# Up projection of a gated FFN: the second pair of weight tiles by seven half-width products in eight of eleven iterations

**Profiler page.** How to read it: one execution, slowest core, us unless ns; L and a number is a source line. 1 busy time by engine, 2 the same in 40 slices (tenths; PEclk the granted TensorE clock), 3 DMA queues, 4 the chain that set the end, 5 groups by cost and what they waited for, 6 DMA issues and landing times.

```text
span 848.8 us, 13049 instructions
## 1 busy us (share of the span) xinstructions
PE 840.5 (99%) x4397; PEld 719.8 (85%) x4397; DVE 582.2 (69%) x1147; ACT 447.6 (53%) x826; POOL 391.5 (46%) x524
## 2 busy tenths in 40 slices
PE   8999999999999999999999999999999999999997
PEld 7888888888888888999998899888888888888885
DVE  6677787788766768966543466555555555799895
ACT  6566666877666654534452435444333344455562
POOL 5454434343433446986776326555555555000002
PEclk9999999999999999999999999999999999999999
DMA  7541223322222222343337533333333333245484
GB/s 224 159 125 51 74 76 96 92 81 80 82 81 81 63 59 66 112 128 109 88 119 249 153 125 116 119 108 107 110 108 113 117 117 117 80 163 195 157 283 156
DMA packets 137624, 100.66 MB, mean 119 GB/s; under 512 B 7431, under 2 KB 122063, under 8 KB 137572
## 3 DMA queue, kind: packets, MB, share of 16 engines
q1 hardware_dynamic: 136666, 96.81, 37.0%
q10 hardware_dynamic: 906, 3.20, 1.1%
HBM read 91.81 MB, written 8.17 MB: 118 GB/s over the span
## 4 chain that ended last, share of the span: by engine, by line
PE 96%; DVE 1%; DMA 1%; POOL 0%; ACT 0%; issue 0%; DVEq 0%; SPq 0%
PE banks L1979 27%; PE banks L1981 27%; PE banks L1980 27%; PE banks L2155 2%; PE banks L2064 2%; PE banks L2063 2%; PE banks L2394 1%; PE banks L2392 1%; PE banks L2393 1%; PE banks L2127 1%; PE banks L2134 1%; DMA scratch<-in_x_dram 1%; PE banks L2118 1%; PE banks L2256 1%; PE banks L2255 1%; PE banks L2254 1%
## 5 line engine op out<-in xcount | busy, mean ns | idle before, releaser
L781 POOL TENSOR_TENSOR ring_lo<-ring_raw,ring_hi 128x256 fp32r<-128x256 f32 x412 | 318.2, 805 | 288.6 <-ACT ring_hi L919 288.4
L1979 PE MATMUL banks<-u_hi,ring_hi 128*128 128x512 f32 (+1 forms) x720 | 277.2, 385 | 0.5 <-POOL ring_lo L805 0.5
L1981 PE MATMUL banks<-u_hi,ring_lo 128*128 128x512 f32 (+1 forms) x720 | 272.3, 378 | 0.0
L1980 PE MATMUL banks<-u_lo,ring_hi 128*128 128x512 f32 (+1 forms) x720 | 271.9, 378 | 0.0
L1981 PEld LDWEIGHTS banks<-u_hi,ring_lo 128*128 128x128 f32 x720 | 135.4, 188 | 25.7
L1979 PEld LDWEIGHTS banks<-u_hi,ring_hi 128*128 128x128 f32 x720 | 135.5, 188 | 24.4 <-DVE u_lo L1376 0.8
L1980 PEld LDWEIGHTS banks<-u_lo,ring_hi 128*128 128x128 f32 x720 | 135.7, 188 | 23.4
L1818 DVE SCALAR_TENSOR_TENSOR wide<-banks,cols,wide 128x511 f32<-128x511 f32 x88 | 65.8, 748 | 97.0 <-ACT wide L1260 91.4
L919 ACT CAST ring_hi<-ring_raw 128x1024 fp32r<-128x1024 f32 x104 | 108.2, 1042 | 28.9 <-PE banks L1981 24.3
L1260 ACT ACTIVATE wide<-banks,cols 128x512 f32<-128x512 f32 x44 | 34.3, 779 | 98.0 <-PE banks L1981 98.0
L788 POOL TENSOR_SCALAR norm_ms<-norm_ss 128x1 f32<-128x1 f32 x15 | 5.8, 387 | 139.2 <-ACT pages L929 139.2
(11 more groups left out here) (278 smaller groups left out, 1570.0 us busy)
## 6 DMA issues: line engine op xcount, KB each, us to landing
ring_raw<-in_w_ffn_up_dram SPq DMA_DIRECT2D x88, 256.0 KB, 3.2
ring_raw<-in_w_in_dram SPq DMA_DIRECT2D x60, 256.0 KB, 3.4
ring_raw<-in_w_ffn_down_dram SPq DMA_DIRECT2D x55, 256.0 KB, 3.1
ring_raw<-in_w_gate_dram SPq DMA_DIRECT2D x48, 256.0 KB, 3.1
ring_raw<-in_w_out_dram SPq DMA_DIRECT2D x16, 256.0 KB, 2.9
second_tokens<-wide SPq DMA_DIRECT2D x10, 384.0 KB, 3.8
scratch<-second_tokens SPq DMA_DIRECT2D x10, 384.0 KB, 3.7
scratch<-in_x_dram SPq DMA_DIRECT2D x4, 512.0 KB, 5.5
```

Source lines behind the costliest of these rows:

```text
L781: last = pool.tensor_tensor(wlo[:, r, c], raw[:, r, c], whi[:, r, c].bitcast(F32), ALU.subtract)
L1979: pe.matmul(out, lhs_hi, rhs_hi, start=start, stop=False)
L1980: pe.matmul(out, lhs_hi, rhs_lo, start=False, stop=False)
L1981: return pe.matmul(out, lhs_lo, rhs_hi, start=False, stop=stop)
```

**Old kernel.**

- time, median of 3: 850.45 us (850.3 to 850.5)
- profiled execution, span: 848.8 us
- PE busy: 840.5 us (99%)
- VectorE (DVE) busy: 582.2 us (69%)
- ScalarE (ACT) busy: 447.6 us (53%)
- GpSimd (POOL) busy: 391.5 us (46%)
- chain that ended last: PE 96%, DVE 1%, DMA 1%

**Reference program.**

```python
def conv_ffn(u, w_up, conv_w, conv_b, w_down):          # u 512x1024, D_FF = 2816, all float32
    h = u @ w_up                                        # 512 x 5632
    h = lax.conv_general_dilated(h, conv_w[:, None, :], window_strides=(1,), padding=((CONV_W - 1, 0),), ...,
                                 feature_group_count=2 * D_FF) + conv_b      # 3 taps along the tokens
    gate, up = jnp.split(h, 2, axis=-1)
    return (jax.nn.gelu(gate, approximate=True) * up) @ w_down
```

**Patch.** In iterations 2 to 9 the second pair of tiles (gate and up of the second block) is computed as a 2 by 2 block product, with the contraction cut in two halves and the tokens in two halves, by seven products of 4 contraction steps and 256 tokens. VectorE forms four combinations of the weight quarters per iteration and, once, four of the tokens; ScalarE casts their high parts, VectorE subtracts two of the low parts of the weight forms and GpSimd the other two. ScalarE copies partial sums out of PSUM bank 4, and VectorE adds two result halves from banks 4 and 5. The pages for the new forms come from the split tokens: those of iterations 0 to 3 are stored to DRAM and loaded back ahead of the down projection. The Fori loops of the stage are unrolled.

```diff
+SEVEN_UP = range(2, 10)
+SPLIT_PG = (0, 4, 8, 12, 16, 0, 4, 8, 12, 28, 24)
+TOKEN_PG = (32, 36, 40, 20, 16, 0, 4, 8, 12, 28, 24)
+N_SPILLED = 4
+T_FORM_PG = 24
+W_BANK, E_BANK, GATE_BANK, UP_BANK = 4, 5, 2, 3
...
+        def up_form(q):
+            if q == 1:
+                return whi[:, UP_SLOT[1], 0:512], wlo[:, UP_SLOT[1], 0:512], scratch[:, 0, :]
+            if q == 4:
+                return pages[:, 22, :], pages[:, 23, :], scratch[:, 2, :]
+            pg = W_FORM_PG + 2 * (q - 2)
+            return pages[:, pg, :], pages[:, pg + 1, :], scratch[:, 1, :] if q == 2 else up_raw(1, 0)
+        def t_form(q, ks):
+            pg, c = T_FORM_PG + 4 * (q - 1), ks.start // 2
+            if ks.stop - ks.start == 2:
+                return [pages[:, pg + i, :].rearrange("p (k n) -> p k n", k=2) for i in (c, 2 + c)]
+            return [pages[:, pg + i, 256 * (ks.start % 2):256 * (ks.start % 2) + 256].unsqueeze(1) for i in (c, 2 + c)]
+        fifth_copy, u2_copy = v_feat[:, 0:256], v_feat[:, 256:512]
...
+                        if j == 1 and i - 1 in SEVEN_UP:
+                            n = i - 1 - SEVEN_UP[0]
+                            if c == 0:
+                                sp.wait_ge(up_sums, 4 * n + 4)
+                            else:
+                                sp.wait_ge(up_rest_lo, 2 * n + 1)
...
+            def spill(k):
+                sp.wait_ge(act_lo, 2 * k + 2)
+                sp.dma_start(split_dram[k], pages[:, SPLIT_PG[k]:SPLIT_PG[k] + 4, :].bitcast(F32)).then_inc(spilled, 16)
...
+            def up_lows(i):
+                w_lo(B_UP + 4 * i, B_UP % RING)
+                if i - 1 in SEVEN_UP:
+                    n = i - 1 - SEVEN_UP[0]
+                    for q in (3, 4):
+                        pool.wait_ge(up_form_hi, 4 * n + q)
+                        hi, lo, src = up_form(q)
+                        half_low(lo, src, hi).then_inc(up_rest_lo, 1)
+                for t in range(B_UP + 4 * i + 1, B_UP + 4 * i + 3):
+                    w_lo(t, t % RING)
+                t = up_tile(i, 1)
+                if i in SEVEN_UP:
+                    pool.wait_ge(w_hi_done, t + 1)
+                    hi, lo = up_quarter(1, 1)
+                    half_low(lo, up_raw(1, 1), hi).then_inc(w_lo_done, 1)
+                else:
+                    w_lo(t, t % RING)
...
+            for i in range(1, FH):
+                up_lows(i)
+            pool.wait_ge(spilled, 16 * N_SPILLED)
+            pool.wait_ge(tile_used, up_tile(SEVEN_UP[-1], 1) + 1)
+            for k in range(N_SPILLED):
+                load_split(k)
...
+            def up_forms_high(i):
+                n = i - SEVEN_UP[0]
+                for q in range(1, 5):
+                    act.wait_ge(up_sums, 4 * n + q)
+                    if n >= 1:
+                        act.wait_ge(up_prod, 5 * (n - 1) + q + 1)
+                    hi, _, src = up_form(q)
+                    act.copy(hi, src).then_inc(up_form_hi, 1)
+            def seven_up(i):
+                n, more = i - SEVEN_UP[0], i + 1 in SEVEN_UP
+                act.wait_ge(up_prod, 5 * n + 1)
+                act.wait_ge(conv, 5 * (2 * i - 1) + 2)
+                act.copy(psum[:, GATE_BANK, 0:256], psum[:, W_BANK, 0:256]).then_inc(up_copied, 1)
+                act.wait_ge(up_prod, 5 * n + 2)
+                if n >= 1:
+                    act.wait_ge(up_edge, 2 * n)
+                act.copy(fifth_copy, psum[:, E_BANK, 0:256]).then_inc(up_copied, 1)
+                act.wait_ge(up_prod, 5 * n + 3)
+                act.copy(u2_copy, psum[:, W_BANK, 0:256]).then_inc(up_copied, 1)
+                act.wait_ge(tile_used, up_tile(i, 0) + 1)
+                whole_high(up_tile(i + 1, 0))
+                act.wait_ge(up_prod, 5 * n + 4)
+                act.wait_ge(conv, 5 * (2 * i - 1) + 4)
+                act.copy(psum[:, UP_BANK, 0:256], psum[:, W_BANK, 0:256]).then_inc(up_copied, 1)
+                if more:
+                    up_forms_high(i + 1)
+                act.wait_ge(up_edge, 2 * n + 2)
+                act.wait_ge(conv, 5 * (2 * i))
+                tap(i, 1, 0)
+                act.wait_ge(tile_used, up_tile(i, 1) + 1)
+                tap(i, 1, 1)
+                if more:
+                    last_quarter_high(i + 1)
+                else:
+                    whole_high(up_tile(i + 1, 1))
+                gelu(i, 1)
...
+            for i in SEVEN_UP:
+                first_unit(i)
+                seven_up(i)
                 split_tokens(i)
...
+            def up_weight_sums(i):
+                n = i - SEVEN_UP[0]
+                for c in range(2):
+                    dve.wait_ge(raw_loaded[UP_SLOT[c]], 32 * (up_tile(i, c) // RING + 1))
+                if n == 0:
+                    dve.wait_ge(t_form_lo, 8)
+                else:
+                    dve.wait_ge(up_form_lo, 2 * n)
+                    dve.wait_ge(up_rest_lo, 2 * n)
+                s1, s2, s3, s4 = (up_form(q)[2] for q in range(1, 5))
+                dve.tensor_tensor(s1, up_raw(1, 0), up_raw(1, 1), ALU.add).then_inc(up_sums, 1)
+                dve.wait_ge(up_sums, 4 * n + 1)
+                dve.tensor_tensor(s2, s1, up_raw(0, 0), sub).then_inc(up_sums, 1)
+                dve.tensor_tensor(s3, up_raw(0, 0), up_raw(1, 0), sub).then_inc(up_sums, 1)
+                dve.wait_ge(up_sums, 4 * n + 2)
+                dve.tensor_tensor(s4, up_raw(0, 1), s2, sub).then_inc(up_sums, 1)
+            def up_forms_low(i):
+                n = i - SEVEN_UP[0]
+                for q in range(1, 3):
+                    dve.wait_ge(up_form_hi, 4 * n + q)
+                    hi, lo, src = up_form(q)
+                    dve.tensor_tensor(lo, src, hi.bitcast(F32), sub).then_inc(up_form_lo, 1)
+            def up_edges(i):
+                n = i - SEVEN_UP[0]
+                dve.wait_ge(up_copied, 4 * n + 4)
+                dve.tensor_tensor(psum[:, UP_BANK, 256:512], psum[:, W_BANK, 0:256], fifth_copy, ALU.add)\
+                   .then_inc(up_edge, 1)
+                dve.wait_ge(up_prod, 5 * n + 5)
+                dve.tensor_tensor(psum[:, GATE_BANK, 256:512], psum[:, E_BANK, 0:256], u2_copy, ALU.add)\
+                   .then_inc(up_edge, 1)
...
             u_low(2, TT)
+            dve.wait_ge(h_stored, 16 * TT)
+            dve.wait_ge(xs_done, 2 * TT)
+            dve.wait_ge(u_lo_done, TT + 2)
+            t_sums_first(0)
+            t_sums_first(1)
             u_low(3, TT)
-
-
...
+            for i in range(1, SEVEN_UP[-1] + 1):
+                ffn_taps(2 * i, i, 0, (0,))
+                if i == 1:
+                    t_forms_low(0)
+                else:
+                    up_forms_low(i)
+                ffn_taps(2 * i, i, 0, (1,))
+                ffn_product(2 * i, 0, first_tokens)
+                if i == 1:
+                    t_forms_low(1)
+                if i + 1 in SEVEN_UP:
+                    up_weight_sums(i + 1)
+                if i in SEVEN_UP:
+                    up_edges(i)
+                ffn_taps(2 * i + 1, i, 1)
+                dve.wait_ge(act2_stored, 16 * i)
+                ffn_product(2 * i + 1, 1, second_raw[:, 0:512])
+                token_sums(i)
...
+            def turned(q):
+                return lambda ks: t_form(q, ks)
+            def seven_up(i):
+                n = i - SEVEN_UP[0]
+                pe.wait_ge(w_lo_done, up_tile(i, 0) + 1)
+                one_of_seven(W_BANK, up_quarter(0, 0), quarter(0, 0)).then_inc(up_prod, 1)
+                if n == 0:
+                    pe.wait_ge(t_form_lo, 8)
+                else:
+                    pe.wait_ge(up_edge, 2 * n)
+                pe.wait_ge(up_form_lo, 2 * n + 1)
+                one_of_seven(E_BANK, up_form(1), turned(1)).then_inc(up_prod, 1)
+                pe.wait_ge(up_form_lo, 2 * n + 2)
+                pe.wait_ge(up_copied, 4 * n + 1)
+                one_of_seven(W_BANK, up_form(2), turned(2), True).then_inc(up_prod, 1)
+                one_of_seven(GATE_BANK, up_quarter(0, 1), quarter(1, 0), True).then_inc(tile_used, 1)
+                pe.wait_ge(up_rest_lo, 2 * n + 1)
+                pe.wait_ge(up_copied, 4 * n + 3)
+                one_of_seven(W_BANK, up_form(3), turned(3), True).then_inc(up_prod, 1)
+                pe.wait_ge(up_rest_lo, 2 * n + 2)
+                one_of_seven(E_BANK, up_form(4), quarter(1, 1), True).then_inc(up_prod, 1)
+                pe.wait_ge(w_lo_done, up_tile(i, 1) + 1)
+                pe.wait_ge(up_copied, 4 * n + 4)
+                pe.wait_ge(up_edge, 2 * n + 1)
+                one_of_seven(UP_BANK, up_quarter(1, 1), turned(4), True).then_inc(tile_used, 1)
+            for j in range(2):
+                ffn_unit(2 + j, 1, j)
+            for i in SEVEN_UP:
+                ffn_unit(2 * i, i, 0)
+                seven_up(i)
+            for j in range(2):
+                ffn_unit(2 * FH - 2 + j, FH - 1, j)
...
             def first_ready(k):
-                pe.wait_ge(act_lo, 2 * k + 2)
```

(141 more changed lines are left out.)

**Effect.** The kernel now needs 2.6% more time.

The kernel after took 873.03 us (median of 4 runs, 870.82 to 874.97), the kernel before on the same chip 850.38 us: a ratio of 1.0264, 95% interval 1.025 to 1.0279. That is 22.6 us slower; 846.2 us had been forecast.

The account below looks back on a forecast made before the run. TensorE was taken to bound the up projection, busy all 21.7 us of an iteration. Likeliest was 6.2 us less matmul time against 2 us of new waits, giving 846.2 us, range 843.4 to 851.

Parts of the forecast that it names:

- The matmuls save 6 to 6.4 us: Up projection, second pair: 48 wide matmuls (10.85 us) become 84 narrow (10.1 us), 0.75 to 0.8 us less per iteration.
- VectorE has room, 18.9 us of work for an iteration of 20.9: Up projection: sums, low parts and PSUM additions add about 6.9 us to VectorE per iteration; fits, but tightly in order.
- TensorE waits at the seventh product for some 0.2 to 0.3 us per iteration, about 2 us in all: Up projection: next weight sums precede the first edge addition, so TensorE waits there or for a low part.
- The once-made token forms go into VectorE's idle time of iterations 0 and 1: Start of the up projection: VectorE makes the token forms in its idle time; no cost was given.
- The 4 MB from DRAM land before they are needed: Tokens brought back land during iteration 10 and early in the down projection, most before needed.
- The way to a slower kernel: Up projection: VectorE's ordered chain exceeds 20.9 us, eight iterations lose about 2.5 us, 853 us; chance of slower 0.19.

**Why the prediction was wrong.**

The main cause: the change was slower because GpSimd, in each iteration, made a low part that wasn't needed yet ahead of the low part of the third weight form, whose source tile the next load was waiting for. That tile came free late, so the load of the next weights, VectorE's four sums of weight quarters behind it, the first edge addition (of two parts of a result half in PSUM) behind them and at last the seventh product came late. With these two pieces of GpSimd's work exchanged, and nothing else, the kernel took 849.57 us instead of 873.03, and TensorE's waits at the seventh product fell from 16.1 to 0.8 us. With GpSimd's order left as it was and only the third form written to another page, so that the load no longer waits for GpSimd, it took 855.42 us: letting the tile go alone gives back 17.6 of the 23.5 us. The exchange only brings the kernel back level with the one before (850.45 us).

- *The matmuls save 6 to 6.4 us.* Near. Narrow matmuls start 0.12 us apart, wide ones 0.23. With the order exchanged and the token forms of VectorE cut away, so that TensorE doesn't wait in the stage, the kernel took 844.49 us against 850.32 on the same chip, 5.8 us less.
- *VectorE has room, 18.9 us of work for an iteration of 20.9.* Right in size: 18.32 us busy in 20.98 us with the order exchanged. With the order as in the change it was busy 17.14 us in an iteration of 22.48 us and stood for the load in it: it was starved, not full.
- *TensorE waits at the seventh product for some 0.2 to 0.3 us per iteration, about 2 us in all.* This is the step that failed. The place was right. The size was worked out from durations of VectorE alone, as if its inputs were there, and the place of the two new low parts in GpSimd's order was in no term. The traced wait was 1.3 to 4.9 us in each of seven iterations and 16.1 us in all, since the weight sums started when the load landed, and in each of them the load was issued 0.08 to 0.09 us after GpSimd had read the raw tile. The diff showed it: the load waits on `up_rest_lo`, the third form's source is a row of the raw ring, and in GpSimd's program that row is read behind a whole tile's low part of 3.71 us, which itself waits for ScalarE's cast of a tile that only the next iteration needs.
- *The lower clock* wasn't in the sum. After waits of 4.9 and 2.7 us wide matmuls stood up to 0.43 us apart instead of 0.23, which with the narrow ones is some 3.6 us (an estimate from the starts); the kernel with the order exchanged ran at a mean granted clock of 0.999, that with the change at 0.993.
- *The once-made token forms go into VectorE's idle time of iterations 0 and 1.* Wrong, by 5.1 us: cutting them away took the exchanged kernel from 849.57 to 844.49 us. VectorE was busy 32.91 of 34 us from 512 to 546 us, so the first convolution step of iteration 1, the first form and once the edge came late, and TensorE waited 1.8, 1.6 and 0.8 us. Even without the main cause the kernel would have come out at 849.57 us and not 846.2.
- *The 4 MB from DRAM land before they are needed.* Right: TensorE has no wait in the down projection. With the store and the load of the tokens left out the waits at the seventh product were the same (16.3 us) and the time 870.18 us, 2.9 us less, within overlapping ranges.
- *The way to a slower kernel was an iteration at the pace of VectorE's chain, some 22 us, and 853 us.* The direction came true, the pace and the reason didn't: iterations 3 to 9 took 23.1 us on average, and the first wait, 4.9 us, stands ahead of them. The same chain of VectorE fits into 20.98 us once its load comes in time. With the first edge addition moved ahead of the sums, and GpSimd's order left, the kernel took 863.56 us, only 9.5 us less, as the late sums then held the second product of the next iteration for 10.1 us.

**What to carry to other kernels.**

Who reads a buffer last decides when it can be loaded again; when work moves to an idle engine, ask where in that engine's order the read stands, and put reads that free a buffer ahead of work for later. Sum up not only the durations on an engine but the whole loop from a buffer's release through load, sums and product back to the next release: here 17 us of busy time in 22.5 us were no sign of room, but of starving. The DMA queue's own waits name such a release (91.4 us at one line), while TensorE's waits name only the last link. But a wait of the queue is no cost by itself: with the order exchanged the same line still waited 23.1 us in the same stretch, and VectorE no longer waited for the loads.

**What the runs showed of the hardware.**

GpSimd's work beside VectorE's can double the time of VectorE's short sums. In the kernel after, with GpSimd idle, the sums of token blocks over 256 columns take 0.42 us each. With GpSimd's two pieces of work exchanged they meet its low parts of the weight forms and take up to 0.96 us:

```profile
601.95 0.42 DVE L2083 TENSOR_TENSOR wide<-wide 128x256 f32<-128x256 f32 x1
602.29 0.42 DVE L2084 TENSOR_TENSOR wide<-wide 128x256 f32<-128x256 f32 x1
```
```profile
592.66 1.88 POOL L930 TENSOR_TENSOR pages<-ring_raw,pages 128x256 fp32r<-128x256 f32 x2
...
593.98 0.84 DVE L2083 TENSOR_TENSOR wide<-wide 128x256 f32<-128x256 f32 x1
594.51 1.79 POOL L930 TENSOR_TENSOR pages<-scratch,pages 128x256 fp32r<-128x256 f32 x2
...
594.75 0.96 DVE L2084 TENSOR_TENSOR wide<-wide 128x256 f32<-128x256 f32 x1
```

The Trainium skill ("GPSIMD Engine Reference", section "8. Key points") states that GpSimd shares its SBUF interfaces with VectorE, and that VectorE's instructions with two SBUF inputs contend for them; the trace agrees, with 0.42 against 0.84 to 0.96 us. Here it was worth paying: the exchange makes these sums slower and the kernel 23.5 us faster than with the change as it was.
